# First mixer: state-space parameters of both layers at once during the load of x, and the gate product between attention's output groups

## The diff under test

The parameters of the state-space model are computed once, for both layers (32 columns instead of 16), in tiles that outlive the layer. Their load is the first of all; the exponentials stand before the first rounding of x on ScalarE, the two sines between the fourth and the fifth tile of x. VectorE makes the turn angles before its first rest of x, the multipliers after the mean, and the input factors after the first turns, all in layer 0 only; three of the four products by powers of lam_bar become one set of instructions three times as wide. At the mixer's end the two gl groups go between the second and the third ao group. For this the gate product goes to the upper half of h, the last two so results to the tiles of the attention output, and squares for the next normalization to other tiles.

```diff
+        par1 = sb(first_block, "par1", [P, DEPTH, NP1])
+        cols = sb(first_block, "cols", [P, 2, DEPTH, 16])
+        powers = sb(first_block, "powers", [P, 2, STEP - 1, DEPTH, 16])
+        g_powers = sb(first_block, "g_powers", [P, 2, DEPTH, 16, STEP + 1])
+        biases = sb(first_block, "biases", [P, DEPTH, 32])
...
+        MAG4, TAU4 = cols[:, 0, :, :], cols[:, 1, :, :]
+        DT, RD, TH, MAG, NN, TAU, PHC, SN, CS = (b_lo_32[:, 5, 32 * i:32 * i + 32].rearrange("p (l s) -> p l s", l=DEPTH)
+                                                 for i in range(9))
+        tmp = b_lo_32[:, 4, 0:2 * (STEP - 1) * 32].rearrange("p (r n l s) -> p r n l s", r=2, n=STEP - 1, l=DEPTH)
+        LAM = [(powers[:, 0, i, :, :], powers[:, 1, i, :, :]) for i in range(STEP - 1)]
+
+        def both_layers(name, w):
+
+            return par1[:, :, P1[name][0]:P1[name][0] + w]
...
-            for name, n in (("ga", 4), ("gs", 4), ("ao", 4), ("gl", 2), ("so", 4), ("mx", 4)):
+            for name, n in (("ga", 4), ("gs", 4)):
+                groups += [(name, p) for p in range(n)]
+            groups += [("ao", 0), ("ao", 1), ("gl", 0), ("gl", 1), ("ao", 2), ("ao", 3)]
+            for name, n in (("so", 4), ("mx", 4)):
...
+                            sp.dma_start(par1[:, :, :], d["par1"].rearrange("l p n -> p l n")).then_inc(par_in, 16)
                             sp.dma_start(gains[:, :], d["gains"][:, :]).then_inc(gains_in, 16)
...
+                                if name == "so":
+                                    src = [(h_hi[:, i, :], h_lo[:, i, :]) for i in range(4, KD)]
...
-                                src = [(h_hi[:, i, :], h_lo[:, i, :]) for i in range(8)]
+                                src = [(h_hi[:, i, :], h_lo[:, i, :]) for i in range(4)]
+                                src += [(s_hi[:, i, :], s_lo[:, i, :]) for i in range(4)]
...
+                                    act.wait_ge(par_dve, 2)
+                                    pa.done(act.activation(SN, TAU, ACT.Sin, scale=TURN))
+                                    pa.done(act.activation(CS, PHC, ACT.Sin, scale=-TURN))
                             else:
                                 act.wait_ge(x_ready, rest.index(kt) + 1)
 
                         if l == 0:
+                            pa = Count(act, par_act)
+                            act.wait_ge(par_in, 16)
+                            pa.done(act.activation(DT, both_layers("log_dt", 16), ACT.Exp))
+                            act.wait_ge(par_dve, 1)
+                            pa.done(act.activation(MAG, RD, ACT.Exp))
                             act.wait_ge(gains_in, 16)
                         act_rest(act, rest, gain, h_hi, ga, ready)
-                        prefetch(SLOTS)
-                        pa = Count(act, par_act)
-                        act.wait_ge(small_in, 8 * 16)
-                        pa.done(act.activation(DT, pcol("log_dt", 0, 16), ACT.Exp))
-                        act.wait_ge(par_dve, 1)
-                        pa.done(act.activation(MAG, RD, ACT.Exp))
                         prefetch(SLOTS + 1)
-                        act.wait_ge(par_dve, 2)
-                        pa.done(act.activation(SN, TAU, ACT.Sin, scale=TURN))
-                        pa.done(act.activation(CS, PHC, ACT.Sin, scale=-TURN))
                         act_keep_row(act, trig[:, 0, 0:T])
                         prefetch(SLOTS + 2)
...
-                            if name == "ao" and p == 1:
-
+                            if name == "ao" and p == 0:
+
+                                multiplied(act, START1[at1[("gs", 3)]] + 1)
                                 act.wait_ge(ys_done, 4)
                                 prod_round(h_hi[:, 0:4, :], u[:, :, :], 0.5, wait=False)
...
-                                prod_round(s_hi[:, two, :], q[:, 2:4, :], 0.25)
+                                prod_round(h_hi[:, 4 + 2 * p:6 + 2 * p, :], q[:, 2:4, :], 0.25)
                             elif name == "so":
-                                prod_round(h_hi[:, two, :], m[:, two, :], 0.5)
+                                dst = h_hi[:, two, :] if p < 2 else s_hi[:, 2 * p - 4:2 * p - 2, :]
+                                prod_round(dst, m[:, two, :], 0.5)
...
+
+                        def turn_angles():
+
+                            dve.wait_ge(par_in, 16)
+                            for at, v in ((24, ROUND), (25, 0.25), (26, -ROUND)):
+                                step.done(dve.memset(biases[:, :, at:at + 1], v))
+                            dve.wait_ge(par_act, 1)
+                            step.done(tt(TH, both_layers("a_im", 16), DT, ALU.mult))
+                            pd.done(tt(RD, both_layers("a_re", 16), DT, ALU.mult))
+
+                            step.done(ts(NN, TH, 1.0 / TWO_PI, ROUND, ALU.mult, ALU.add))
+                            step.done(ts(NN, NN, ROUND, None, ALU.subtract))
+                            for c in (PI_HI, PI_MID, PI_LO):
+                                step.done(stt(TH, NN, -c, TH, ALU.mult, ALU.add))
+                            step.done(ts(TH, TH, 1.0 / TWO_PI, 0.5, ALU.mult, ALU.min))
+                            step.done(ts(TAU, TH, -0.5, None, ALU.max))
+                            step.done(ts(TH, TAU, 0.25, None, ALU.add))
+                            step.done(ts(NN, TH, ROUND, None, ALU.add))
+                            pd.done(stt(PHC, NN, ROUND, TH, ALU.subtract, ALU.subtract))
+                            step.done(ts(biases[:, :, 0:24], both_layers("b_gate", 24), 0.5, None, ALU.mult))
+                            step.done(ts(TAU4, TAU, 4.0, None, ALU.mult))
+                            step.done(ts(TH, TAU4, ROUND, None, ALU.add))
+                            step.done(ts(TH, TH, ROUND, None, ALU.subtract))
+                            step.done(tt(TAU4, TAU4, TH, ALU.subtract))
+
+                        def times(out, a, b, t, last=None):
+
+                            t0, t1 = t
+                            step.done(tt(t0, a[0], b[0], ALU.mult))
+                            step.done(tt(t1, a[1], b[1], ALU.mult))
+                            step.done(tt(out[0], t0, t1, ALU.subtract))
+                            step.done(tt(t0, a[0], b[1], ALU.mult))
+                            step.done(tt(t1, a[1], b[0], ALU.mult))
+                            (last or step).done(tt(out[1], t0, t1, ALU.add))
+
+                        def multipliers():
+
+                            dve.wait_ge(par_act, 4)
+                            step.done(tt(LAM[0][0], MAG, CS, ALU.mult))
+                            step.done(tt(LAM[0][1], MAG, SN, ALU.mult))
+                            for i in range(1, STEP - 1):
+                                times(LAM[i], LAM[i - 1], LAM[0], (tmp[:, 0, 0, :, :], tmp[:, 1, 0, :, :]),
+                                      pd if i == STEP - 2 else None)
+                            step.done(tt(MAG4, MAG, MAG, ALU.mult))
+                            step.done(tt(MAG4, MAG4, MAG4, ALU.mult))
+
+                        def input_factors():
+
+                            a_re, a_im = both_layers("a_re", 16), both_layers("a_im", 16)
+                            first = [g_powers[:, part, :, :, 0] for part in range(2)]
+                            LR, TA, TB, DEN = TH, RD, DT, TAU
+                            step.done(ts(LR, LAM[0][0], -1.0, None, ALU.add))
+                            step.done(tt(DEN, a_re, a_re, ALU.mult))
+                            step.done(tt(TA, a_im, a_im, ALU.mult))
+                            step.done(tt(DEN, DEN, TA, ALU.add))
+                            step.done(dve.reciprocal(DEN, DEN))
+                            step.done(tt(TA, LR, a_re, ALU.mult))
+                            step.done(tt(TB, LAM[0][1], a_im, ALU.mult))
+                            step.done(tt(TA, TA, TB, ALU.add))
+                            step.done(tt(first[0], TA, DEN, ALU.mult))
+                            step.done(tt(TA, LAM[0][1], a_re, ALU.mult))
+                            step.done(tt(TB, LR, a_im, ALU.mult))
+                            step.done(tt(TA, TA, TB, ALU.subtract))
+                            step.done(tt(first[1], TA, DEN, ALU.mult))
+                            shape = [P, STEP - 1, DEPTH, 16]
+                            times([g_powers[:, part, :, :, 1:STEP].rearrange("p l s n -> p n l s") for part in range(2)],
+                                  [f.unsqueeze(1).to_broadcast(shape) for f in first],
+                                  [powers[:, part, :, :, :] for part in range(2)], [tmp[:, part, :, :, :] for part in range(2)])
+                            times([g_powers[:, part, :, :, STEP] for part in range(2)],
+                                  [g_powers[:, part, :, :, 1] for part in range(2)], LAM[STEP - 2],
+                                  [tmp[:, part, 0, :, :] for part in range(2)])
...
                         else:
+                            turn_angles()
```

(129 more changed lines are left out.)

## What the kernel has to compute

```python
for i in range(DEPTH):                      # DEPTH = 2
    h = rmsnorm(x, norm_mix[i])
    proj = h @ w_in[i]
    q, k, v, cb, cc, cx, u, g = jnp.split(proj, IN_SPLITS, axis=-1)
    ...
    y_attn = sliding_window_attention(q, k, v, attn_sinks[i]) @ w_attn_o[i]
    y_conv = (cb * short_conv(cc * cx, conv_w[i])) @ w_conv_o[i]
    ys = jax.nn.gelu(s5_ssm(u, ssm_a_re[i], ssm_a_im[i], ...))
    y_ssm = (ys * jax.nn.sigmoid(ys @ w_ssm_glu[i])) @ w_ssm_o[i]
    gates = jax.nn.sigmoid(g + b_gate[i]).reshape(b, l, N_BRANCH, D_MODEL)
    merged = gates[:, :, 0] * y_attn + gates[:, :, 1] * y_conv + gates[:, :, 2] * y_ssm
    x = x + merged @ w_mix_o[i]
    ...                                     # feed-forward

def s5_ssm(u, a_re, a_im, b_re, b_im, c_re, c_im, d, log_dt):
    lam = lax.complex(a_re, a_im)
    dt = jnp.exp(log_dt)[:, None]
    lam_bar = jnp.exp(lam * dt)
    b_bar = ((lam_bar - 1.0) / lam)[..., None] * b_c
    ...                                     # x[t] = lam_bar * x[t-1] + b_bar u[t], y = Re(C x) + d u
```

## Baseline

| quantity | value |
|---|---|
| time, median of 3 | 2847.23 us (2847.01 to 2848.3) |
| profiled execution, own time | 2845.19 us |
| its span in the trace | 2843.1 us |
| TensorE matmul busy | 2640.6 us (93%) |
| VectorE busy | 1534.1 us (54%) |
| ScalarE busy | 922.2 us (32%) |
| GpSimd busy | 1122.4 us (39%) |

### One profiled run, no edit

How to read it: one execution, slowest core, us unless ns; L and a number is a source line. 1 busy time by engine, 2 the same in 40 slices (tenths; PEclk the granted TensorE clock), 3 DMA queues, 4 the chain that set the end, 5 groups by cost and what they waited for, 6 DMA issues and landing times. The chain is left out here.

```text
span 2843.1 us, 32528 instructions
## 1 busy us (share of the span) xinstructions
PE 2640.6 (93%) x12732; PEld 2093.4 (74%) x12732; DVE 1534.1 (54%) x1891; ACT 922.2 (32%) x1310; POOL 1122.4 (39%) x507
## 2 busy tenths in 40 slices
PE   5899999999999799999999999599999998699995
PEld 4677777788888577777778888487776677588884
DVE  7995434743345996444563343479725563523234
ACT  4232443322223233342332222244325533322221
POOL 3333333344443333333354443167932223344442
PEclk9999999999999899999999999699989999799997
DMA  4222222253334222222243333222221112232221
GB/s 154 67 57 81 75 76 88 82 170 126 118 104 140 63 60 67 81 71 74 84 161 126 118 118 118 73 88 82 75 74 45 45 37 89 65 99 96 89 89 37
DMA packets 226635, 253.40 MB, mean 89 GB/s; under 512 B 9040, under 2 KB 202960, under 8 KB 226256
## 3 DMA queue, kind: packets, MB, share of 16 engines
q1 hardware_dynamic: 226192, 251.18, 28.1%
q10 hardware_dynamic: 320, 0.52, 0.1%
HBM read 246.96 MB, written 4.19 MB: 88 GB/s over the span
## 5 line engine op out<-in xcount | busy, mean ns | idle before, releaser
L211 POOL TENSOR_TENSOR sb_w_lo<-sb_raw,sb_w_hi 128x1024 fp32r<-128x1024 f32 x404 | 984.3, 2447 | 1467.6 <-ACT sb_w_hi L206 1465.7
L232 PE MATMUL ps<-sb_a_hi,sb_w_hi 128*128 128x512 f32 x1472 | 607.2, 413 | 49.2 <-DVE sb_u L1044 26.5
L206 ACT ACTIVATE sb_w_hi<-sb_raw 128x1024 fp32r<-128x1024 f32 x404 | 422.9, 1056 | 636.2 <-PE ps L234 560.0
L233 PE MATMUL ps<-sb_a_lo,sb_w_hi 128*128 128x512 f32 x1472 | 589.5, 400 | 0.0
L234 PE MATMUL ps<-sb_a_hi,sb_w_lo 128*128 128x512 f32 x1472 | 588.1, 400 | 0.0
L232 PEld LDWEIGHTS ps<-sb_a_hi,sb_w_hi 128*128 128x128 f32 x1472 | 281.5, 191 | 148.0 <-issue 31.1
L232 PE MATMUL ps<-sb_b_hi,sb_w_hi 128*128 128x512 f32 x960 | 381.5, 397 | 9.5 <-PEq L183 4.3
L233 PE MATMUL ps<-sb_b_lo,sb_w_hi 128*128 128x512 f32 x960 | 380.6, 397 | 0.0
L234 PE MATMUL ps<-sb_b_hi,sb_w_lo 128*128 128x512 f32 x960 | 380.5, 396 | 0.0
L234 PEld LDWEIGHTS ps<-sb_a_hi,sb_w_lo 128*128 128x128 f32 x1472 | 281.2, 191 | 69.5
L233 PEld LDWEIGHTS ps<-sb_a_lo,sb_w_hi 128*128 128x128 f32 x1472 | 281.9, 192 | 65.0 <-issue 2.4
(11 more groups left out here) (339 smaller groups left out, 2957.7 us busy)
## 6 DMA issues: line engine op xcount, KB each, us to landing
sb_raw<-in_w_in_dram SPq DMA_DIRECT2D x148, 512.0 KB, 3.7
sb_raw<-in_w_ffn_in_dram SPq DMA_DIRECT2D x88, 512.0 KB, 5.2
sb_raw<-in_w_ff_dram SPq DMA_DIRECT2D x64, 512.0 KB, 3.7
sb_ada<-in_w_ada_dram SPq DMA_DIRECT2D x48, 512.0 KB, 4.3
sb_raw<-in_w_ffn_out_dram SPq DMA_DIRECT2D x44, 512.0 KB, 3.6
sb_raw<-in_w_mix_o_dram SPq DMA_DIRECT2D x16, 512.0 KB, 3.4
sb_raw<-in_w_conv_o_dram SPq DMA_DIRECT2D x8, 512.0 KB, 3.6
sb_raw<-in_w_attn_o_dram SPq DMA_DIRECT2D x8, 512.0 KB, 3.4
```

What stands on the lines that cost most here:

```text
L206: act.activation(w_hi[:, s, :], raw[:, s, :], ACT.Copy).then_inc(hi_done[s], 1)
L211: pool.tensor_tensor(w_lo[:, s, :], raw[:, s, :], w_hi[:, s, :].bitcast(F32), ALU.subtract)\
L232: pe.matmul(out, wh, hi, start=first and i == 0, stop=False)
L233: pe.matmul(out, wh, lo, start=False, stop=False)
```

## Timing with the edit

Faster: a run takes 1.3% less time than it did.

| quantity | before | after |
|---|---|---|
| time, median | 2847.12 us (2844.29 to 2848.3, 4 runs) | 2810.72 us (2808.4 to 2811.55, 4 runs) |
| ratio to before | 1 | 0.9872, 95% interval 0.9855 to 0.9889 |
| profiled execution, own time | 2845.19 us | 2811.51 us |
| its span | 2843.1 us | 2809.4 us |

The account below looks back on a forecast made before the run. TensorE, busy 93% of the span, could gain only from waits set by VectorE's order; layer 0 10.1 + layer 1 13.2 + gate product 10 + shorter waits 4 = 37.3 us, giving 2809.9 us; predicted 2810 us, range 2798 to 2825.

Parts of the forecast that it names:

- the gate product: Mixer's end, both layers: placed between attention's groups, it has two groups of matmuls to hide behind; 2 x 5.0 = 10 us.
- Layer 1: Second layer loses all parameter work: 8 us off the 13.3 us bank wait, 5.2 us from input factors; 13.2 us net.
- the factors: Layer 1, before the first matrix build: 17 us of input factors vanish on VectorE, clearing a 5.2 us TensorE wait.
- later waits: Shorter TensorE waits for states and lags, with VectorE further ahead: 2 us in layer 1 of 2 x 2 us.
- Layer 0: First layer keeps 17 of 37 instructions and has wider, fewer factor instructions: 6.7 - 2.4 + 5.8 = 10.1 us net.
- the normalization's head start behind the mean: Layer 0 on VectorE: normalization sooner after the mean, 12.3 x 20/37 = 6.7 us, scaled by instruction count.
- the vanished wait before the first matrices: Layer 0: TensorE's 5.8 us wait for the first matrix build disappears with wider, fewer factor instructions.
- the slide of the start: Layer 0: Sin table load (1.28 us) and two activations before the first rounding's second half delay everything behind by about 2.4 us.
- Shorter waits for states and lags: Both layers, with VectorE further ahead: TensorE's waits for states and lags shrink, 2 x 2 us.
- The rival: Start: first rounding's new wait delays x and weights 5 us or more, nothing saved, 2853 us; chance of slower 0.01.

## Review

### Why the prediction of 2810 us came true, and which of its terms did not

The main cause: TensorE had waits that VectorE's order of instructions set, and the change took work out of that order or put two groups of matmuls between it and the matmuls that need its result. Of 33.7 us between the two traces, 15.8 us come from layer 1's parameters, 14.9 us from the gate product in both layers, 3.8 us from layer 0's parameters. That the total came within 1 us (2810 against 2810.72 us) is in good part luck. Layer 0 gave 8.3 us less than forecast and the gate product 4.9 us more, so by the two traces the gain is 33.7 us where 37.3 were forecast. The medians, 36.4 us apart, lie nearer because the profiled execution of the kernel before was 1.9 us below its median and that of the changed kernel 0.8 us above.

**Layer 1: right in mechanism, and in size by the sum.** The forecast was 8 us for the normalization that no longer waits behind 12.3 us of parameters, 5.2 us for the factors and 2 us for later waits, 15.2 together; measured 15.8 (10.2 up to the first banks of the state-space input, 5.6 behind them). The normalization now starts 4.4 us after the mean, when ScalarE has copied the row of factors that TensorE spreads over the partitions, against 12.5 before: 8.1 us. A further 2.1 us came because its first subtractions no longer ran into GpSimd (2.56 us instead of 4.64). In the kernel before that group was

```profile
932.15 4.64 DVE L344 TENSOR_TENSOR sb_a_lo<-sb_b_hi,sb_a_hi 128x512 fp32r<-128x512 f32 x4
```

Putting 36 idle products back at that place made the kernel 10.8 us slower (10.1 us between the mean and the banks) and the wait for the banks 13.2 us again (13.3 before, 3.1 with the change); 40 idle products at the factors' place cost 6.2 us and brought 4.9 of the 5.2 us of waiting back. Together that is 17 us by medians, so VectorE's order is shown to be the cause in this layer, and the two bounds stand one behind the other: the second has 10 us of slack once the first is gone.

**Layer 0: mis-sized, 12.1 us forecast (10.1 and 2), 3.8 measured** (1.7 to 5.3 us in the four traces that share this code). Two terms failed, the normalization's head start behind the mean (6.7 us forecast, 4.4 measured) and the vanished wait before the first matrices; the third, the slide of the start, was about right.
- The new instructions behind the mean were scaled by count, 12.3 x 17/37 = 5.6 us. They took 8.1 us (32.87 to 40.97). Two of the 17 took 2.25 and 2.28 us instead of 0.19. At both, GpSimd was in a subtraction of its own:

```profile
34.11 2.42 POOL L217 TENSOR_TENSOR sb_w_lo<-sb_raw,sb_w_hi 128x1024 fp32r<-128x1024 f32 x1
38.22 2.44 POOL L217 TENSOR_TENSOR sb_w_lo<-sb_raw,sb_w_hi 128x1024 fp32r<-128x1024 f32 x1 [1.69 <-ACT sb_w_hi L212]
```

  VectorE's instructions of 34.33 and 38.43 us end at 36.58 and 40.71, just behind GpSimd's 36.53 and 40.66. The old sequence also met two of these, but over 37 instructions. A stall comes once with each of GpSimd's instructions, whatever the count of short ones: 36 idle products with two stalls took 11.9 us and 40 with four took 17.0, which is about 0.21 us for each product and 2.1 us for each stall. The Trainium skill, SBUF — State Buffer, section "Who interferes with whom", states that a VectorE instruction with two SBUF inputs contends with a GpSimd instruction that reads SBUF, and that the second to issue blocks until the first is through; by that rule, the trace agrees: 2.25 us instead of 0.19.
- The slide of the start was forecast at 2.4 us. The mean came 2.75 us later in the trace of the changed kernel and 1.4 to 3.5 us later in all four traces with this start; counted from the first matmul the slide was 2.0 to 3.5 us. With the table load and sines behind the first roundings 1.3 to 2.8 us of it were gone. The load itself took 1.28 us, and the first sine began 1.30 us after the load did. The Trainium skill, ScalarE: Activation LUTs, section "What ACT_TABLE_LOAD costs", gives about 1283 ns for the load, as here, and 2.66 us with a drain; here 1.30 us is all that the trace shows.
- The wait before the first matrices was to vanish (5.8 us) and kept 3.2. The factors for both layers took 13.3 us instead of 17.5, and the matrices behind them 9.2 instead of 7.1, since two of their instructions met GpSimd (2.91 and 2.84 us instead of 0.82; before, one did). Thus, with the normalization 1.7 us earlier, 1.7 + 4.2 - 2.1 = 3.8 us is what layer 0 gained.

**Gate product: right in mechanism, mis-sized the other way.** The forecast was 2 x 5.0 = 10 us, the waits alone, from the premise that time can only come out of TensorE's waits. The stretches gained 7.2 and 7.7 us, and with the gate product alone put back they were 7.7 and 7.6 us longer again and the kernel 13.6 us slower. What was left out is what follows such a wait, 2.2 and 2.7 us of slower matmuls: the granted clock is 0.50 (1.2 GHz, the lower of the two levels) and matmuls start every 0.43 us instead of 0.23, for 10 and 12 of them. In the kernel before, in layer 0 (start:end, length; busy time and count of TensorE, its weight loads, VectorE, ScalarE and GpSimd; granted clock, DMA share, GB/s):

```profile
443.50:448.50 5.00, 0.02 (x1) 0.05 (x1) 2.58 (x2) 3.01 (x3) 1.80 (x2) 0.74 0.30 105
448.50:451.00 2.50, 2.50 (x6) 2.02 (x7) 0.00 (x0) 0.00 (x0) 2.10 (x1) 0.50 0.00 0
451.00:454.00 3.00, 3.00 (x11) 2.34 (x11) 0.00 (x0) 0.00 (x0) 0.00 (x0) 0.72 0.56 174
454.00:457.00 3.00, 3.00 (x14) 2.41 (x13) 0.67 (x1) 0.00 (x0) 0.00 (x0) 1.00 0.00 1
```

With the change the same groups run without an idle gap, at clock 1.00 throughout:

```profile
423.00:434.00 11.00, 11.00 (x49) 8.84 (x48) 5.42 (x4) 5.96 (x6) 3.44 (x2) 1.00 0.25 76
434.00:440.00 6.00, 6.00 (x28) 4.81 (x27) 3.23 (x3) 1.32 (x2) 5.40 (x2) 1.00 0.29 87
440.00:446.00 6.00, 6.00 (x27) 4.82 (x26) 5.00 (x3) 0.81 (x1) 2.41 (x1) 1.00 0.49 166
```

**Shorter waits for states and lags, 2 us in each layer: not seen as such.** The wait for states in layer 1 even grew from 3.1 to 4.9 us. The effect is counted in the sums of the layers above.

The rival, that the new wait at the start would eat all that VectorE frees, fell: the mean of layer 0 came 2.75 us later, but from there to the release of the banks it was 4.4 us less, and the kernel gained. Open is the last part of the difference: the feed-forward parts between the mixers moved by -1.3 and +1.6 us around stretches of low granted clock, and medians and spans differ by 2.7 us; no run isolates this. The gain of layer 0 was not isolated by a run either; its split is read from the traces.

### What to carry to other kernels

Where one engine's order stands in front of a wait of TensorE, price a removal from the next release behind it (here the copied row of factors, 4.4 us after the mean), not from the busy time removed (12.3 us), and then look for the second bound behind the first. A wait that disappears gives back its length and the slow matmuls behind it (here 5.0 us of wait were worth 7.2 and 7.7 us); a wait that is only shortened can keep them, as the rows below show. Short VectorE instructions beside a busy GpSimd are to be priced with about 2 us for each GpSimd subtraction that they meet, on top of about 0.2 us for each of them.

### What the runs showed of the hardware that was not expected

A wait of 13.3 us was followed by hardly more slow matmuls than one of 5.0 us: 11 and 13 in the two layers of the kernel before against 10 and 12, at granted clock 0.50. Behind a shorter wait it varied from one trace to the next. Behind the wait of 3.1 us for the banks in layer 1 of the changed kernel:

```profile
918.00:922.00 4.00, 1.02 (x3) 0.83 (x3) 3.90 (x5) 2.10 (x4) 0.17 (x1) 0.74 0.44 131
922.00:926.00 4.00, 4.00 (x11) 3.14 (x10) 3.96 (x5) 1.06 (x1) 1.38 (x1) 0.50 0.00 0
```

Behind the same wait, with only the gate product put back:

```profile
928.13 0.50 PE L238 MATMUL ps<-sb_a_hi,sb_w_hi 128*128 128x512 f32 x1 [3.12 <-DVE sb_u L1095]
```

```profile
926.00:928.00 2.00, 0.00 (x0) 0.00 (x0) 1.97 (x2) 1.24 (x3) 0.00 (x0) 1.00 0.68 173
928.00:932.00 4.00, 3.87 (x17) 3.14 (x18) 3.97 (x6) 1.06 (x1) 0.22 (x1) 1.00 0.13 45
```

The clock never fell there, and no matmul behind the first was slow. So the length of the wait alone does not tell what follows a wait of 3.1 us; behind the waits of 5.0 us for the gate product, and of 8.8 us and more for these banks, the clock was 0.50 in every trace.

A VectorE instruction that reads one tile was held up by GpSimd as well: the addition of constants to 128x16 that began at 919.15 us in the kernel before took 2.39 us instead of 0.17, while GpSimd's subtraction ran from 919.13 to 921.51.

Small VectorE products and sums of 128x16 or 128x32 take nearly the same, 0.17 to 0.20 us, and follow each other every 0.21 to 0.23 us, so that two layers' parameters in one instruction cost hardly more than one layer's; one of 128x96 took 0.33 us.
